# Six mixer weight slices cast from DRAM to DRAM by Pool's queue, then loaded from scratch, in one decoder layer on eight cores

## What was changed

Six slices of the mixer with odd numbers (`w_in` 1, 3, 7, 5 and 11, `conv_w` 1) are no longer cast into slots, neither in tile 0 nor in tile 1. Pool's queue casts them from the input in DRAM to `wscratch` in DRAM, one ahead of each of the casts 12 to 17 of the paired feed-forward (its down slices 1 to 6, counted from 0). In tiles 0 and 1 SyncE's queue loads them from `wscratch`; their stores in tile 1 go away. In SyncE's program for tile 0 the limits of the weight loops around the store of `h1` and the conv stacks are moved, so that these loads, and the stores between them, are issued earlier.

```diff
+EARLY = [("cols", "win", 1), ("cols", "win", 3), ("cols", "win", 7), ("cols", "cv", 1), ("cols", "win", 5),
+         ("cols", "win", 11)]
...
         if self.plan[w][0] == "mem":
             return False
+        if self.plan[w] in EARLY:
+            return False
         return w < self.begin[1] or w < self.begin[2] and self.late(w)
...
         m0 = tables.begin[0] + 19
-        weights(m0 + 4)
+        weights(m0 + 7)
         e.wait_ge(S["h1_rdy"], DC)
         e.dma_start(out=h1dram[:, :, :], in_=hr[:, 1, :, :]).then_inc(h1_sem, 16)
+        weights(m0 + 9)
         stacks(0, 0, 3)
-        weights(m0 + 7)
+        weights(m0 + 12)
         stacks(0, 3, 8)
         weights(m0 + 20)
...
-        casts(0, tables.begin[1])
+        casts(0, tables.begin[0] + 12)
+        for n, desc in enumerate(EARLY):
+            kind, key, j = desc
+            e.dma_start(out=scratch[sids[desc], :, :], in_=w_d[key][j]).then_inc(scr_sem[sids[desc]], 16)
+            casts(tables.begin[0] + 12 + n, tables.begin[0] + 13 + n)
+        casts(tables.begin[0] + 12 + len(EARLY), tables.begin[1])
```

## The computation

```python
h = h + 0.5 * swiglu(rms_norm(h, ffn1_norm), ffn1_w_gu, ffn1_w_down)      # d_ff 2816
n = rms_norm(h, mix_norm)
p = n @ w_in + b_in                                   # 1024 x 6144
a_val, a_gate, b_u, b_v, g_a, g_b = split(p, 6)
y_a = silu(layer_norm(causal_depthwise_conv(a_val * sigmoid(a_gate)))) @ w_a_out
y_b = (gelu(b_u) * (tril(sgu_w) @ layer_norm(gelu(b_v)) + sgu_b)) @ w_b_out
h = h + (sigmoid(g_a) * y_a + sigmoid(g_b) * y_b) @ w_out
h = h + cross_attention(rms_norm(h, xattn_norm), rms_norm(mem, mem_norm), w_q, w_kv, w_o)
h = h + 0.5 * swiglu(rms_norm(h, ffn2_norm), ffn2_w_gu, ffn2_w_down)
return rms_norm(h, final_norm)
```

## Where the time went without the edit

| | us |
|---|---|
| time, median of 3 runs | 3460.51 (3459.6 to 3759.85) |
| the profiled execution's own time | 3469.07 |
| its span on the slowest core | 3467.5 (cores 3451.3 to 3467.5) |
| TensorE busy in it | 3295.9 (95%) |
| Pool's DMA queue (q0), share of 16 engines' span | 15.6%, 82.58 MB |
| SyncE's DMA queue (q1), share of 16 engines' span | 43.3%, 522.24 MB |

### One profiled run, no edit

How to read it: one execution, slowest core, us unless ns; L and a number is a source line. 1 busy time by engine, 2 the same in 40 slices (tenths; PEclk the granted TensorE clock), 3 DMA queues, 4 the chain that set the end, 5 groups by cost and what they waited for, 6 DMA issues and landing times.

```text
span 3467.5 us, 52143 instructions; the slowest of 8 cores (3451.3 to 3467.5 us)
## 1 busy us (share of the span) xinstructions
PE 3295.9 (95%) x18132; PEld 1561.3 (45%) x18459; DVE 1356.9 (39%) x2127; ACT 1237.6 (36%) x2014; POOL 486.9 (14%) x494
## 2 busy tenths in 40 slices
PE   4899799879999999999999999999999999999997
PEld 3444345334544454444544445444544445444453
DVE  3221454235431644234442444325443354424443
ACT  2111444234422553225522455215432255223541
POOL 0000000000000311014110131003110041101400
PEclk8999999989999999999999999999999999999999
DMA  9977999987764643555444653446435564446432
GB/s 204 215 170 137 198 231 198 212 231 223 192 200 176 210 166 123 188 180 200 156 150 154 215 190 135 163 169 217 158 132 191 165 220 148 146 161 214 164 139 75
DMA packets 103836, 617.10 MB, mean 178 GB/s; under 512 B 14240, under 2 KB 22688, under 8 KB 48544
## 3 DMA queue, kind: packets, MB, share of 16 engines
q1 hardware_dynamic: 82128, 522.24, 43.3%
q0 software_dynamic: 12240, 82.58, 15.6%
q10 hardware_dynamic: 9216, 8.92, 0.8%
HBM read 608.70 MB, written 87.56 MB: 201 GB/s over the span
## 4 chain that ended last, share of the span: by engine, by line
PE 81%; DMA 7%; ACT 4%; DVE 4%; issue 3%; POOL 0%; SPq 0%; DVEq 0%; another core or an unknown queue 0%; ACTq 0%; POOLq 0%
PE ps L690 52%; PE ps L769 14%; PE ps L801 3%; PE ps L832 3%; DMA sb_hid<-ascratch 3%; PE ps L928 2%; DMA sb_wslots<-wscratch 2%; DMA sb_wslots<-w_kv 1%; PE ps L735 1%; PE ps L745 1%; PE ps L703 1%; PE ps L706 1%; ACT sb_gv L1204 1%; ACT sb_sq L1052 1%; DMA wscratch<-sb_xg 1%
## 5 line engine op out<-in xcount | busy, mean ns | idle before, releaser
L690 PE MATMUL ps<-sb_xg,sb_wslots 128*128 128x512 bf16 x3510 | 776.3, 379 | 6.1 <-DVE sb_hid L1349 2.2
L690 PEld LDWEIGHTS ps<-sb_xg,sb_wslots 128*128 128x128 bf16 x3584 | 350.0, 98 | 425.0 <-issue 5.0
L769 PE MATMUL ps<-sb_hid,sb_wslots 128*128 128x512 bf16 x2415 | 533.3, 379 | 2.5
L690 PE MATMUL ps<-sb_gv,sb_wslots 128*128 128x512 bf16 x2302 | 509.5, 380 | 11.9 <-DVE sb_hid L1366 9.2
L690 PE MATMUL ps<-sb_xn,sb_wslots 128*128 128x512 bf16 (+1 forms) x1954 | 452.8, 377 | 30.9 <-DMA sb_wslots<-w_kv 16.7
L1349 DVE TENSOR_TENSOR sb_hid<-ps,sb_tmpf 128x512 bf16<-128x512 f32 x330 | 228.2, 692 | 581.4 <-PE ps L690 468.9
L769 PEld LDWEIGHTS ps<-sb_hid,sb_wslots 128*128 128x128 bf16 x2464 | 241.2, 98 | 290.6
L690 PEld LDWEIGHTS ps<-sb_gv,sb_wslots 128*128 128x128 bf16 x2352 | 230.3, 98 | 287.3 <-issue 11.8
L690 PEld LDWEIGHTS ps<-sb_xn,sb_wslots 128*128 128x128 bf16 x2016 | 191.2, 99 | 253.6 <-issue 59.2
L1052 ACT ACTIVATE sb_sq<-sb_hr 128x512 bf16<-128x512 f32 x320 | 196.0, 616 | 281.9 <-DVE sb_hr L1546 271.0
L690 PE MATMUL ps<-sb_hid,sb_wslots 128*128 128x512 bf16 x1251 | 291.2, 379 | 1.7
(11 more groups left out here) (164 smaller groups left out, 3211.2 us busy)
## 6 DMA issues: line engine op xcount, KB each, us to landing
sb_wslots<-wscratch SPq DMA_DIRECT2D x300, 1024.0 KB, 5.8
sb_wslots<-wscratch SPq DMA_DIRECT2D x100, 704.0 KB, 4.1
wscratch<-sb_wslots SPq DMA_DIRECT2D x42, 1024.0 KB, 19.1
sb_hid<-ascratch SPq DMA_DIRECT2D x256, 135.8 KB, 4.6
sb_wslots<-ffn_w_gu POOLq DMA_DIRECT2D x27, 1024.0 KB, 22.3
sb_wslots<-w_in POOLq DMA_DIRECT2D x18, 1024.0 KB, 12.9
sb_hr<-x SPq DMA_DIRECT2D x8, 2048.0 KB, 10.9
y<-sb_hr SPq DMA_DIRECT2D x8, 2048.0 KB, 8.9
```

What stands on the lines that cost most here:

```text
L690: ins = e.matmul(po[:, 0:n], wv[:, c, cc * P:(cc + 1) * P], src[:, c, 0:n], start=c == 0, stop=c == DC - 1)
L769: ins = e.matmul(po[:, :], wv[:, j, :], hid[:, j, :], start=j == 0, stop=j == FC - 1)
```

## Expected

The prediction took the weight pipeline, not only TensorE, to set the pace in the first two of eight tiles, with 42.0 us of DMA waits. Gains of 20 us and 5 us, taken as 24, gave 3437 us, 8 in 10 between 3412 and 3460.

## Measured

Change in run time: -0.28%.

| | us |
|---|---|
| ratio of the changed kernel to the kernel before | 0.9972, 95% interval 0.9962 to 0.9983 |
| on the 3460.51 us of before | 9.7 us less: 3450.8 (5.9 to 13.1 less) |
| the profiled execution's own time (before 3469.07) | 3450.67 |
| its span on the slowest core (before 3467.5) | 3449.1, cores 3435.6 to 3449.1 |

The ratios here leave disturbed executions out, so they are used and not the medians. The profiled execution of before, at 3469.07 us, lay 8.6 us above the median of before, so the two spans differ by more than the ratio says.

The account below looks back on a forecast made before the run.

Parts of the forecast that it names:

- The total for tile 1: Tile 1: the slice wait should go and about half of the stack wait with it, 20 us gained.
- a wait of 11.3 us for a slice: Between 200 and 800 us: TensorE's wait for a weight slice from scratch, 11.3 us, should go.
- half of a wait of 19 us for stacks: Tile 1: about half of the 19 us stack wait should go, as four slices less are cast and stored around it.
- casts and stores that go away: Tile 0: six casts become loads, 23 us of DMA; tile 1: six casts and six stores become six loads, 42 us.
- the term of tile 0: Tile 0: conv stacks queue behind slice loads and stores on SyncE's queue, so only 5 of about 12 us count as gain.
- the stall for one of full DMA engines: Between 200 and 800 us: TensorE's DMA waits, 42.0 us together, fall where the engines are full, shares 1.01 and 0.87.
- The paired feed-forward did not starve: 220 to 360 us: some 45 us of DMA left free; down slices, slots free some 60 us ahead, should not starve.
- the casts to DRAM were priced too low: About 170 to 270 us: six casts to DRAM take 42 us of DMA, about 7 us a slice, priced like casts to SBUF.
- the doubled price: Adverse case: casts to DRAM cost double, paired feed-forward waits, stacks queue later; 30 us lost, 3490 us; slower by over 2% 0.02.
- The rival: Tile 0, from the experiments: casts to DRAM keep DMA engines full up to 360 us and the backlog delays the stacks; no chance given.

## Afterwards

### Why the prediction was wrong

The direction was right and the size was not: a gain of about 24 us was forecast, and 9.7 us (5.9 to 13.1) came. The main cause is the order of SyncE's queue in tile 0. The change put slice stores and loads, and a later store of h1, ahead of the conv stacks; TensorE's waits there (345 to 480 us) grew from 19.5 to 26.8 us a core. With the same casts and loads but the stacks issued first, the waits were 19.4 us. With the new order put into the kernel before and nothing else, they were 27.6 us. The times go the same way, but less surely: stacks first took 0.9928 (0.9908 to 0.9948) of the time of before, the changed kernel 0.9972, the order alone 1.0012 (1.0000 to 1.0024), and the first of these was not run side by side with the changed kernel.

- **The total for tile 1 came out, and in part by luck: 20 us were forecast, and the waits fell by 19.2 us a core** (26.4 to 7.2, from 640 to 860 us). The forecast was added up from a wait of 11.3 us for a slice, which should go, and half of a wait of 19 us for stacks. But only three of eight cores had such a wait for a slice (11.3, 9.5 and 6.2 us); the other five waited longer for their stacks instead (14.5 to 19.4 us, against 6.2 to 11.1). And on the core whose lines were read, the waits for stacks were the other way round: 19.6 us in tile 0 and 11.1 in tile 1, where the prediction put about 12 and 19. Of the 19.2 us, 9.9 are waits for stacks, 3.4 for slices and 5.9 other waits. The prediction put the gain down to casts and stores that go away. With the six slices cast again in tile 1, but not stored, the wait was 13.0 us already; how much of that the stores alone bring, and how much tile 0, was not run.

- **The step that failed is the term of tile 0: 5 us of gain were counted, and 7.3 us were lost.** By the waits 25 us were counted and 11.9 came, and this term is 12.3 of the 13 us between them. The prediction did see that stacks would queue behind slices on SyncE's queue, but only cut a gain of 12 us down to 5 for it. Of the 12.3 us the order took 7.4: with the stacks first that loss was gone. The gain of 5 us did not come even then (19.4 us against 19.5); why was not tested. The prediction took the stall for one of full DMA engines, which less DMA work must shorten. The trace says otherwise. From 345 to 480 us core 7 went from

```profile
345.00:480.00 135.00, 120.07 (x860) 54.75 (x859) 69.14 (x121) 61.64 (x93) 6.86 (x13) 0.95 0.97 214
```

to

```profile
345.00:480.00 135.00, 106.09 (x794) 48.27 (x793) 59.98 (x107) 53.25 (x83) 5.28 (x10) 0.90 0.89 207
```

  The third last number is the granted clock, the second last the DMA share: the engines are less full, 0.89 after 0.97, and yet TensorE is busy for 14 us less (its waits grew more than the mean, from 14.9 to 28.9 us). With the stacks first the share on that core was 0.99 and the wait 19.2 us. So the share does not tell how long TensorE waits. What the change did was to put transfers ahead of the stacks: between 335 and 440 us SyncE waited 41 to 64 us a core for casts of slices that it had to store, against 5.2 to 7.7 before. The h1 store went out 14 us later and the first stacks 2.6 us later. The first twelve stack transfers then landed in 20.2 us, against 6.7 with the stacks first (means of the eight cores' medians). The Trainium skill, "DMA: Bandwidth & Descriptors", section "Queues, rings and completion order", says that on each DMA engine descriptors are consumed in ring order; 20.2 us against 6.7 agrees with it.

  That is not the whole account. In the kernel before no slice transfer stood right ahead of the stacks either, and they took 15.7 us. And with the new order alone they landed in 16.5 us, hardly later than before, but went out later: the copies into DRAM from which they are read back, on ScalarE's queue, landed in 35.2 us instead of 13.3. That the order lengthens the wait is shown; by which ways, and how much each takes, stays open.

- **The paired feed-forward did not starve, as forecast.** The waits up to 345 us are 52.5 us a core before and 51.5 after, and TensorE of core 7 is busy for every microsecond from 220 to 340 us. But the casts to DRAM were priced too low. From 150 to 360 us Pool's queue on core 7 took 49.0% of 210 us for 16.54 MB before, 6.2 us per MB, and 71.6% for 19.70 MB after. With the 13.41 MB that are not the six casts at 6.2, an estimate gives 67 us for the six, 11 us each and not 7. That is most of the way to the doubled price with which the prediction let the change lose 30 us, but TensorE did not wait for it: the casts of the down projection's slices landed in 28.7 us instead of 6.7 (medians of core 7), within their lead. The DMA share of that stretch rose from 0.71 to 0.98 and left no room.

- **The rival, that the backlog of these casts delays the stacks,** is true where tile 0 gets no relief: with the six slices still cast into slots there, and the old order, its waits were 24.9 us against 19.5. In the changed kernel the mean wait leaves nothing to it, since issuing the stacks first, with all six casts to DRAM in place, brings it back to 19.4 us.

- **The base.** The waits were read from an execution of 3469.07 us and taken off 3460.51. So some of them may be larger than in a usual execution; how much was not measured.

### What to carry to other kernels

A transfer that the next matmul waits for must be counted by its place in its queue: list what was moved ahead of it, what that has to wait for, and look at its time from issue to landing, and at that of the copy that it reads, before any share of busy engines. When slices are moved from one queue to another, put the transfers that are waited for (here the stacks) in first and the slices, which have up to seven slots of lead, behind them. And a wait read from one core of one execution is no term of the sum before the other cores show it too, and before it is read tile by tile.

### What the runs showed of the hardware

A cast from DRAM to DRAM took more of the DMA engines than the same cast into SBUF: about 11 us against 6.5 us for a slice of 1.05 MB, by the estimate above from the shares of Pool's queue. The share is the time that the packets took, and the engines were fuller then (a DMA share of 0.98 instead of 0.71), so part of that may be the fuller engines; the cast by itself was not measured.
